# A new order for the opening of a two-layer trunk kernel: input tiles, tables, modulation products

**Profile.** One profiled execution on the slowest core, in us unless ns is written; L12 is line 12 of the kernel. 1 busy time (PEld: TensorE's weight loads), 2 busy tenths in 40 slices (PEclk: granted clock), 3 DMA queues, 4 the chain that ended last, 5 costly groups with the idle time before them and its releaser, 6 DMA issues. The chain is left out here.

```text
span 2566.9 us, 56396 instructions
## 1 busy us (share of the span) xinstructions
PE 2460.8 (96%) x23200; PEld 2336.1 (91%) x23200; DVE 1331.9 (52%) x2342; ACT 986.3 (38%) x1870; POOL 320.6 (12%) x398
## 2 busy tenths in 40 slices
PE   6999989999999999999989998999999999999998
PEld 5889889999999999879988888899999999988898
DVE  4566652677433434653555666427773343356534
ACT  3545532333234424442355455323332353254422
POOL 1222210000011101100012222100000010011000
PEclk9999999999999999999989999999999999999999
DMA  7101014111244323214221110231113332222132
GB/s 266 44 31 39 31 40 141 44 42 50 100 110 98 86 100 96 69 50 145 83 82 37 39 38 23 82 109 42 45 50 91 87 93 81 85 65 72 40 112 83
DMA packets 55687, 193.88 MB, mean 76 GB/s; under 512 B 9032, under 2 KB 9198, under 8 KB 55328
## 3 DMA queue, kind: packets, MB, share of 16 engines
q1 hardware_dynamic: 40304, 147.34, 17.1%
q0 software_dynamic: 15152, 43.24, 6.3%
HBM read 177.97 MB, written 8.39 MB: 73 GB/s over the span
## 5 line engine op out<-in xcount | busy, mean ns | idle before, releaser
L716 PE MATMUL proj<-h_hi,w_hi 128*128 128x320 f32 x3072 | 748.5, 324 | 10.5 <-DVE h_lo L2099 7.0
L716 PE MATMUL proj<-h_lo,w_hi 128*128 128x320 f32 x3072 | 705.8, 310 | 0.0
L716 PE MATMUL proj<-h_hi,w_lo 128*128 128x320 f32 x3072 | 699.5, 309 | 1.2 <-issue 1.2
L2099 DVE TENSOR_TENSOR w_lo<-raw,w_hi 128x1024 fp32r<-128x1024 f32 x232 | 288.9, 1245 | 517.5 <-ACT w_hi L1549 517.3
L716 PEld LDWEIGHTS proj<-h_hi,w_hi 128*128 128x128 f32 x3072 | 504.6, 189 | 31.3 <-issue 8.9
L716 PEld LDWEIGHTS proj<-h_lo,w_hi 128*128 128x128 f32 x3072 | 517.5, 189 | 0.0
L716 PEld LDWEIGHTS proj<-h_hi,w_lo 128*128 128x128 f32 x3072 | 514.5, 188 | 0.0
L716 PE MATMUL mix<-area 64*64 64x64 f32 (+7 forms) x8176 | 475.6, 238 | 27.4 <-DVE area L2308 11.7
L716 PEld LDWEIGHTS mix<-area 64*64 64x64 f32 (+4 forms) x8176 | 403.1, 142 | 87.5 <-issue 44.7
L1549 ACT ACTIVATE w_hi<-raw 128x1024 fp32r<-128x1024 f32 x232 | 245.7, 1059 | 584.3 <-PE proj L716 397.1
L1549 ACT ACTIVATE area<-mix 128x384 f32<-128x384 f32 (+8 forms) x422 | 187.0, 466 | 566.9 <-PE mix L716 416.8
(11 more groups left out here) (294 smaller groups left out, 2682.0 us busy)
## 6 DMA issues: line engine op xcount, KB each, us to landing
raw<-in_w_in SPq DMA_DIRECT2D x128, 512.0 KB, 3.5
raw<-in_w_mb SPq DMA_DIRECT2D x96, 512.0 KB, 3.5
raw<-in_w_mod POOLq DMA_DIRECT2D x32, 512.0 KB, 4.6
area<-in_bias POOLq DMA_DIRECT2D x64, 128.0 KB, 4.5
raw<-in_w_out SPq DMA_DIRECT2D x16, 512.0 KB, 3.5
merged<-in_w_mod SPq DMA_DIRECT2D x10, 512.0 KB, 7.2
out_x<-area SPq DMA_DIRECT2D x10, 512.0 KB, 2.6
area<-in_x_sample SPq DMA_DIRECT2D x2, 2048.0 KB, 8.6
```

What stands on the lines that cost most here:

```text
L716: return T.matmul(out, l, r, start=start, stop=stop)
L2099: return V.tensor_tensor(out, a_, b_, op)
```

**Starting point.**

| | before |
|---|---|
| time, median of 3 (lowest to highest) | 2569.44 us (2567.51 to 2570.72) |
| profiled execution: time, span | 2568.52 us, 2566.9 us |
| TensorE busy (matmul) | 2460.8 us, 96% |
| VectorE busy | 1331.9 us, 52% |
| ScalarE busy | 986.3 us, 38% |
| GpSimd busy | 320.6 us, 12% |
| moved by DMA | 193.88 MB, mean 76 GB/s |
| DMA rate in the first 64 us (slice 1 of 40) | 266 GB/s |

**Reference program.**

```python
def rmsnorm(x, g):
    xf = x.astype(jnp.float32)
    xf = xf * lax.rsqrt(jnp.mean(xf * xf, axis=-1, keepdims=True) + EPS)
    return (xf * g.astype(jnp.float32)).astype(x.dtype)

# cond = c for latent tokens, c_ctx for context tokens; mod = SiLU(cond) @ w_mod + b_mod
shift, scale, gate = jnp.split(mod, 3, axis=-1)
h = rmsnorm(x, p['g_pre']) * (1.0 + scale) + shift
proj = h @ p['w_in']          # then four mixers, merge, w_out, residual
```

**Modification.**

- x is loaded by tiles, with one semaphore for tiles 0 and 1 and one for tiles 2 to 4. VectorE squares and sums tiles 0 and 1, ScalarE tiles 2 to 4; the normalising is split as well (VectorE 0 to 2, ScalarE 3 and 4).
- The constants come in two groups: cond, ident and vecs at once, the others after GpSimd's power of the mean squares. What VectorE makes of the tables stands behind `h_split(0)`.
- ScalarE runs a SiLU on a zeroed tile ahead of its wait for the constants.
- A fourth place (`pair_area`) takes modulation pairs; four pairs are issued before the start, in place of three.
- In layer 0's `rows` the two blocks of a pair are one moving operand of 256 columns.
- The products of pair 7 and the turning of inputs 6 and 7 stand ahead of pieces 3 and 4 to 7.

```diff
-        mod_slots = [raw[:, RING:2 * RING], view(merged_t, 2, KT, 128), view(merged_t, 2, KT, 128, at=2 * D)]
+        mod_slots = [raw[:, RING:2 * RING], view(merged_t, 2, KT, 128), view(merged_t, 2, KT, 128, at=2 * D), pair_area]
...
         @block.sync
         def _(sp):
+            def load_x_tiles():
+                for t in range(TILES):
+                    src = I["x_sample"][128 * t:128 * t + 128, :] if t < 4 else I["x_prompt"]
+                    here = x_early if t < 2 else x_late
+                    sp.dma_start(x_tm[:, t, :], src).then_inc(here.sem, here.step)
...
-            load_x()
+            load_x_tiles()
...
-                    if p >= 3:
-                        sp.wait_ge(mod_mm.sem, mod_mm.at(0, p - 2))
+                    if p >= MOD_SLOTS:
+                        sp.wait_ge(mod_mm.sem, mod_mm.at(0, p - MOD_SLOTS + 1))
...
                     load_pair(0)
                     load_pair(1)
                     load(0, I["w_in"][0, 0, 0, :, :])
-                    load_pair(2)
+                    for p in range(2, MOD_SLOTS):
+                        load_pair(p)
                     start(sp)
-                    for p in range(3, KT):
+                    for p in range(MOD_SLOTS, KT):
                         load_pair(p)
...
-            for dst, src in ((cond_raw, I["cond"]), (vecs_t, I["vecs"]), (ident, I["ident"]), (ones, I["ones"]), (tri_t, I["tri"]),
-                             (strict_t, I["strict"]), (dist, I["dist"]), (small_t, I["small"])):
-                pool.dma_start(dst[:, :], src).then_inc(consts_in.sem, 16)
+            for dst, src in ((cond_raw, I["cond"]), (ident, I["ident"]), (vecs_t, I["vecs"])):
+                pool.dma_start(dst[:, :], src).then_inc(consts_first.sem, 16)
...
                 if layer == 0:
+                    power(layer, x_sq, 1, x_rn, 5)
+                    for dst, src in ((dist, I["dist"]), (tri_t, I["tri"]), (ones, I["ones"]), (strict_t, I["strict"]), (small_t, I["small"])):
+                        pool.dma_start(dst[:, :], src).then_inc(consts_rest.sem, 16)
                     load_small(0)
-                    pool.wait_ge(consts_in.sem, N_CONST)
-                    power(layer, x_sq, 1, x_rn, 5)
+                    pool.wait_ge(consts_rest.sem, N_REST)
...
                     def rows(p):
...
-                        mod_products(mod_slots[p % 3], [out[:, 0, x, :] for x in range(2)])
+                        for k in range(KT):
+                            g = 32 * (k % 4)
+                            last = mm(out[g:g + 32, 0], cond[:, k, :], mod_slots[p % MOD_SLOTS][:, :, k, :], k < 4, k >= 4)
+                        last.then_inc(mod_mm.sem, mod_mm.step)
...
                         if k == 0:
                             pe.wait_ge(x_n.sem, x_n.at(0, 1))
+                            pe.wait_ge(act_opening.sem, 2)
...
                     piece(2)
-                    piece(3)
                     rows(7)
                     channels(6)
                     turned(6)
-                    piece(4)
+                    piece(3)
                     channels(7)
                     turned(7)
-                    piece(5)
-                    piece(6)
-                    piece(7)
+                    for k in range(4, KT):
+                        piece(k)
...
-            act.wait_ge(consts_in.sem, N_CONST)
             act.wait_ge(cond_zero.sem, 1)
-            A.activation(cond[:, :, 0:2], cond_raw[:, :].rearrange("p (k g) -> p k g", g=2), ACT.Silu).then_inc(cond_ready.sem, cond_ready.step)
+            A.activation(cond[:, :, 0:2], cond[:, :, 0:2], ACT.Silu)
+            act.wait_ge(consts_first.sem, N_FIRST)
+            A.drain()
+            A.activation(cond[:, :, 0:2], cond_raw[:, :].rearrange("p (k g) -> p k g", g=2), ACT.Silu).then_inc(act_opening.sem, act_opening.step)
...
-                    act.wait_ge(x_in.sem, x_in.at(0, 2))
-                    for t in range(TILES):
+                    act.wait_ge(x_late.sem, 3 * x_late.step)
+                    for t in (2, 3, 4):
                         last = A.activation(x_n_v[:, t, :], x_tm[:, t, :], ACT.Square, accum_out=stat[:, t:t + 1])
                     last.then_inc(x_ss.sem, x_ss.step)
...
                     rows(0)
+                    act.wait_ge(x_rn.sem, x_rn.at(0, 1))
+                    for t in (3, 4):
+                        last = copy(x_n_v[:, t, :], x_tm[:, t, :], stat[:, t:t + 1])
+                    last.then_inc(act_opening.sem, act_opening.step)
...
-                    lam_products(0)
-                    ab_weights(0)
+                    dve.wait_ge(x_early.sem, 2 * x_early.step)
+                    for t in range(2):
+                        mul(x_n_v[:, t, :], x_tm[:, t, :], x_tm[:, t, :])
+                    dve.wait_ge(consts_first.sem, N_FIRST)
+                    fence()
+                    V.tensor_reduce(stat[:, 0:2], x_n_v[:, 0:2, :], AX.X, ALU.add)
                     dve.wait_ge(x_ss.sem, x_ss.at(layer, 1))
+                    fence()
                     V.tensor_scalar(stat[:, 0:5], stat[:, 0:5], 1.0 / D, EPS, ALU.mult, ALU.add).then_inc(x_sq.sem, x_sq.step)
...
-                    shift_and_scale(0)
                     dve.wait_ge(x_rn.sem, x_rn.at(layer, 1))
-                    for t in range(TILES):
+                    for t in range(3):
                         last = V.tensor_scalar(x_n_v[:, t, :], x_tm[:, t, :], stat[:, t:t + 1], None, ALU.mult)
                     last.then_inc(x_n.sem, x_n.step)
+                    shift_and_scale(0)
                     shift_and_scale(1)
                     split_lo(0, 0, 0)
                     shift_and_scale(2)
                     h_split(0)
+                    tables()
+                    ab_weights(0)
+                    lam_products(0)
                     for k in range(3, KT):
```

More of the change, by code:

```diff
@@ L30 @@
 RING, SPLITS = 2, 2
-MOD_RING = 4
+MOD_RING, MOD_SLOTS = 4, 4
 MOD_PRE, MOD_GATE, MOD_PAIRS = 16, 8, 16
@@ L159, in program @@
         proj_taken = Signal("proj_taken", 4 * BRANCH_PROJ, first=2)
-        mod_in, later_in = ([Signal(f"{n}{i}", 0, step=16) for i in range(k)] for n, k in (("mod_in", 3), ("later_in", 2)))
+        mod_in, later_in = ([Signal(f"{n}{i}", 0, step=16) for i in range(k)] for n, k in (("mod_in", MOD_SLOTS), ("later_in", 2)))
         mod_mm, mod_row, mod_sel = (Signal(n, KT + MOD_PAIRS) for n in ("mod_mm", "mod_row", "mod_sel"))
@@ L164, in program @@
         rope_in = Signal("rope_in", 2, step=16)
-        consts_in = Signal("consts_in", 0, step=16)
+        consts_first, consts_rest = (Signal(n, 0, step=16) for n in ("consts_first", "consts_rest"))
+        x_early, x_late = (Signal(n, 0, step=16) for n in ("x_first_tiles", "x_other_tiles"))
         layer_in2 = [Signal(f"layer_in{i}", 1, step=16) for i in range(5)]
-        cond_ready, cond_zero = (Signal(n, 0) for n in ("cond_ready", "cond_zero"))
+        act_opening, cond_zero = (Signal(n, 0) for n in ("act_opening", "cond_zero"))
         mod_ready = Signal("mod_ready", KT)
-        level_here = Signal("level_in", 0, step=16)
         ab_split, ab_row, ab_t = Signal("ab_split", 1), Signal("ab_row", 1), Signal("ab_t", 1)
-        x_in = Signal("x_in", 4, step=16)
+        x_in = Signal("x_in", 2, step=16)
         x_sq = Signal("x_sq", 1)
@@ L238, in program @@
         level_in = pre.take(LEVELS * 384)
+        pair_area = pre.take(2, KT, 128)
         end = Area(TILES * D)
@@ L370, in program @@
         AB_MID, AB_NEG_MID = 6, 9
-        N_CONST = 8 * 16
+        N_FIRST, N_REST = 3 * 16, 5 * 16
         started = ctx.enter_context(nc.semaphore("started"))
@@ L401, in load_pair @@
                 def load_pair(p):
-                    if p >= 3:
-                        sp.wait_ge(mod_mm.sem, mod_mm.at(0, p - 2))
+                    if p >= MOD_SLOTS:
+                        sp.wait_ge(mod_mm.sem, mod_mm.at(0, p - MOD_SLOTS + 1))
                         held(sp)
                     for x in range(2):
-                        sp.dma_start(mod_slots[p % 3][:, x], I["w_mod"][0, KT * x + p, :, :].rearrange("p (k c) -> p k c", k=KT)).then_inc(
-                            mod_in[p % 3].sem, mod_in[p % 3].step)
+                        sp.dma_start(mod_slots[p % MOD_SLOTS][:, x], I["w_mod"][0, KT * x + p, :, :].rearrange("p (k c) -> p k c", k=KT)).then_inc(
+                            mod_in[p % MOD_SLOTS].sem, mod_in[p % MOD_SLOTS].step)
                 if layer == 0:
@@ L504, in _ @@
                 if layer == 0:
-                    pool.wait_ge(mod_mm.sem, mod_mm.at(0, 6))
+                    pool.wait_ge(mod_mm.sem, mod_mm.at(0, 7))
                     held(pool)
-                    pool.dma_start(level_in[:, :], I["level"]).then_inc(level_here.sem, 16)
+                    pool.dma_start(level_in[:, :], I["level"]).then_inc(consts_rest.sem, 16)
                 def load_later(b, j):
@@ L712, in _ @@
             begin(pe, 0)
-            pe.wait_ge(consts_in.sem, N_CONST)
```

(18 more changed lines are left out.)

**Effect.** Run time stayed within half a per cent, down by 0.21%.

| | before | changed |
|---|---|---|
| time, median of 22 runs (lowest to highest) | 2569.73 us (2566.01 to 2574.33) | 2565.01 us (2558.5 to 2569.66) |
| ratio, 95% interval | | 0.9979 [0.9973, 0.9985] |
| profiled execution: span | 2566.9 us | 2559.8 us |
| TensorE busy | 2460.8 us | 2458.2 us |

The account below looks back on a forecast made before the run. In the first 51 us, full DMA queues held TensorE for pair 2 until 23.62 us, then three engines handed eighths of h around. Terms 1.0 + 1.8 + 1.7 - 1.2 = 3.3 us: 2569.4 to 2566.1 us, range 2561.5 to 2570.0.

Parts of the forecast that it names:

- a term for the wide products: Opening's modulation products: 32 short matmuls take 1.08 us, half as many wider ones perhaps 0.6; 1.8 us gained over about four steps.
- the order's term: TensorE's opening: pair 7's products ahead of piece 3, later pieces behind the turned input; 1.7 us gained.
- The early data: Opening: some 0.7 MB of tables go after modulation pair 2, which lands sooner; 1.0 us gained of 1.8 us.
- the norm was hidden behind pair 2: Opening: x normalised some 5 us earlier, but the turned input stands behind pair 2, so only that pair's landing counts.
- VectorE's table work: About 2.5 us of tables, ab weights and lambda products moved into the chain; waits hide half, 1.2 us lost.
- The fourth place: Fourth place for modulation pairs in the opening: adds nothing by itself, since TensorE didn't wait for pairs 3 to 7.

**Why the prediction held, and where its steps did not.**

The forecast was 2566.1 us, a gain of 3.3 us, with a change inside 0.2% as the likeliest; measured were 2565.01 us and a ratio of 0.9979 [0.9973, 0.9985], a gain of 3.9 to 6.9 us or 0.15 to 0.27%. Time and direction held. The gain forecast lies below that interval, and that the sum came so near was partly luck: a term for the wide products that was not there stood against an order worth twice its term.

In what follows "the GpSimd row" is GpSimd's first power of ten columns, a fixed point behind the opening: 78.93 us before, 73.95 us changed.

**The main cause is TensorE's new order.** Putting the order back in the changed kernel moved the GpSimd row from 73.95 to 77.39 us, 3.44 of the 4.98 us that the whole change gives there, and brought the time to a ratio of 1.0000 [0.9991, 1.0009] to the kernel before. The order alone in the old kernel gave a ratio of 0.9986 [0.9977, 0.9996]. In all eight kernels profiled the way from pair 5's products to the GpSimd row takes 42.9 us with the new order and 46.3 us with the old one. Pieces 3 and 4 of the block wait for VectorE's h_lo (0.68 and 1.56 us in the old kernel), and they stood ahead of pair 7's products and of the turning of input 7, which need nothing of h. So a piece's wait, and the 1.1 us of the piece itself, was passed to the modulation chain, and that chain feeds the later pieces. With the order changed, pair 4's products to pair 7's take 8.43 us instead of 10.25, and pair 7's products to the end of the pieces 9.14 instead of 10.68.

**Where the order's term was too small.** The prediction had the mechanism and counted 1.7 us, by two single idle times (VectorE 2.62 us, TensorE 1.56 us). It measured 3.4 us. Two delays stand in a row, one ahead of pair 7's products and one ahead of its channels, and both sit on the loop TensorE, VectorE, ScalarE, VectorE, TensorE, so they add: 1.8 and 1.5 us in the changed kernel's stretches.

**The wide products' term was wrong.** 16 products of 256 columns were to be 0.5 us shorter than 32 of 128, for 1.8 us in all. A pair took 1.07 us after 1.08; each product went from a median of 273 to 379 ns, and the step of TensorE stayed at 2.80 us. The columns of a pair are the same 4096, so halving the number of instructions gave nothing here; no run changed the columns.

**The early data were worth 1.6 us, and not by the step given.** The prediction let pair 2 land 1.0 us sooner and passed that on whole. Pair 2's products started 3.19 us sooner (20.43 for 23.62), yet with all tables issued first again they came 2.0 us later and the GpSimd row moved by 0.03 us, in one profile; the time of that kernel, a ratio of 0.9990 [0.9979, 1.0002], does not decide. Behind pair 2 TensorE waits for pair 4 near 28.1 us (1.67 and 1.21 us), which has the same bytes ahead of it in both orders: by 28 us the changed kernel had moved 9.8 MB and the one with the tables first 9.9 MB. In the changed kernel the queues moved 397 to 420 GB/s from 8 to 22 us, with a busy share above 1.0. The Trainium skill, page "DMA: Bandwidth & Descriptors", section Bandwidth, puts the ceiling of the ports at 435.2 GB/s; the trace agrees, staying just under it.

An early x is part of it. With the norm on one engine each, all tables first and ScalarE waiting for them, x was normalised at 25.77 us instead of 18.7, and pair 4's products went back to 29.88 us, where the old kernel has them (29.79), from 28.16. The prediction had said that the norm was hidden behind pair 2; in that kernel and in the one with the order alone, TensorE waited for the norm by 0.30 and 0.68 us before its first turned input. That x alone did it is argued and not shown: in that execution pair 2's products also came at 22.97 us and took 1.93 us. With the norm alone put back on one engine each, the GpSimd row came 0.64 us later, by one profile whose first data came 1.25 us sooner, so the sharing may be worth more. Which of ScalarE's earlier start and the tables' later place does the rest was not taken apart.

**VectorE's table work cost nothing instead of 1.2 us.** It runs from 28.17 to 30.1 us, beside TensorE's products of pair 4, and since those waited 1.67 us for their data, pair 3's channels, which VectorE takes next, came late as well. This cover is thin. Where pair 4 hardly waits for its data, the step to pair 5 takes longer than the 2.84 us of the changed kernel: 3.77 us with the norm and ScalarE late, and 3.64 us with only the order put back, where x was early but pair 3's products took 1.56 us. There pair 4 started 0.69 us sooner than in the changed kernel and pair 5 0.11 us later. So the forecast's 1.2 us is near the price without the cover, 0.8 to 0.9 us in these two.

**The fourth place: not settled, and the reason given for it failed.** The prediction put it at nothing since pairs 3 to 7 were not what TensorE waited for; in the changed kernel TensorE waits 1.67 us for pair 4. With three places the GpSimd row was at 73.54 us, 0.41 us earlier, but pair 0's products had started 1.18 us earlier. Counted from those, pair 4's products came 0.84 us later with three places than with four. That is one profile.

The sum in the end: 1.6 for early x and data (with whatever the fourth place gives), 0 for the wide products, 3.4 for the order, 0 for the table work, together 5.0 us, against 1.0, 1.8, 1.7 and -1.2 in the forecast.

**What to carry to other kernels.**

In an engine with a fixed order, put work that waits for nothing of the loop (here the next pair's products) ahead of work that waits for the loop's end, above all where the first feeds the loop; add the stalls in a row rather than picking the largest. When a transfer is made to land earlier, look for the next transfer behind it: if that one has the same bytes ahead, its landing is the limit, and the limit behind it (here VectorE's table work) may stand close. Before counting on fewer and wider products, look for a row which shows that their number, and not their columns, sets the time.

**What the runs showed that I had not expected.**

The same products of one pair took 1.07, 1.46 or 1.93 us for pair 2, and 1.07 to 1.94 us for pair 3, from one execution to another, after waits of TensorE for data of 1.3 to 2.9 us ahead of pair 2. In the kernel before, pair 2's products started at 23.62 us and took 1.93 us, and the granted clock fell to 0.50, the lower level, 1.2 GHz. Its stretches (length; busy of PE, PEld, DVE, ACT and POOL; granted clock, DMA share, GB/s) show an engine that had been busy 1.06 us of the 4 before that (0.68 us in the first row below, and 0.38 us from 22 to 24 us):

```profile
20.00:22.00 2.00, 0.68 (x14) 0.24 (x6) 1.13 (x4) 1.22 (x2) 0.64 (x1) 1.00 1.05 414
...
24.00:26.00 2.00, 2.00 (x35) 1.51 (x28) 0.74 (x2) 0.00 (x0) 0.64 (x1) 0.50 1.02 408
```

In the changed kernel with the old order the same products took 1.93 us from 19.89 us on, and the column reads 1.00:

```profile
20.00:22.00 2.00, 2.00 (x17) 0.79 (x17) 0.00 (x0) 0.00 (x0) 1.39 (x3) 1.00 1.03 391
```

There the duration is that of the lower level, and the column does not show it. Slow products, together with a wait of 0.68 us for x, put pair 4's start 1.15 us later in the old kernel with the new order than in the old kernel itself, which is why stretches between two rows say more here than starts alone.
